# Rebuilding the head of a Hyena-and-pooling block: filter network ahead of x, transposes four tiles at a time, norms on GpSimd, quarter 0 in the common order

## Chip, cores, metric

One Trainium2 chip, 8 cores, each with one batch element and its own copy of the weights; there is no exchange between cores. The metric is device microseconds of the slowest core. The engines are PE (TensorE), PEld (its weight loads), DVE (VectorE), ACT (ScalarE), POOL (GpSimd) and SP (SyncE); a "q" behind a name is that engine's queue issuing a transfer.

## What is computed

x is (8, 2048, 1024) fp32. Cut to what matters:

```python
h = rms_norm(x, g_norm)                          # x / sqrt(mean(x^2) + eps) * g, per token
proj = h @ w_in + b_in                           # hy_in (3 x 1024), hy_z, pl_in, pl_z, two gates
uc = centred_short_conv(hy_in, conv_w, conv_b)   # 3 taps along the sequence
x0, x1, v = split(uc)
# implicit filters: three sine layers of width 64 over 33 position features
h3 = sin(fr*(sin(fr*(sin(fr*(z @ w1 + b1)) @ w2 + b2)) @ w3 + b3))
k = (h3 @ w4) * exp(-t * deltas)                 # forward and backward filter, 1024 channels each
v = bidir_long_conv(v * x1, k_fwd, k_bwd, d)     # length 2048, by a Fourier transform
out_h = (v * x0 * silu(hy_z)) @ w_hyena_out
out_p = (multiscale_pool_mixer(pl_in) * silu(pl_z)) @ w_pool_out
merged = sigmoid(g0) * out_h + sigmoid(g1) * out_p
out = rms_norm(x + merged @ w_out, g_final)
```

## The kernel before

Every engine has its own program, written out by hand, with semaphores between them; nothing reorders it. Each core works in this order.

**The head.** SP loads 16 tiles of x (128 tokens by 1024, fp32). ACT squares and sums each tile (`square`), takes the root (`std`), DVE the reciprocal (`rstd`); tiles are scaled to bf16 (`norm`), the even ones on DVE, the odd ones on ACT. PE transposes each scaled tile in 8 matmuls against the identity (`transpose_x`), and DVE multiplies each transposed tile by g while it copies it from PSUM to hT, reordering the tokens in groups of four (`gain`, one tensor_tensor per tile). hT (channels on partitions, 2048 tokens) is the input of every projection. In between run the first two layers of the filter network. A layer has two pages (512 columns each): a matmul in fp32 (`filt` in the PE program), the argument with its bias (`filt_arg`, ACT), a range reduction in two instructions (`filt`, DVE) and the sine (`filt_sin`, ACT). The third layer has four pages, steps 4 to 7: its weights stand twice side by side, so that the result appears on both halves of the partitions. Its first two matmuls come behind the transposes and the rest inside quarter 0. `first_words` (ACT) and `net_words` (DVE) split the result into bf16 words in HA and HB, in which the filter matmul takes it; `weight_words` (DVE) does the same with w4.

**Four quarters**, q = 0 to 3, 256 channels each. A quarter projects x1 and v for two chunks of 128 channels (`u_proj(q, cc, w)`: 4 groups of 8 matmuls of 512 columns), makes the filter of 16 time chunks (`time_filter`, three matmuls each; `decay` on ACT gives the factor, `filter_evac` on DVE multiplies), runs the short convolution (`u_evac`, `u_center` on ACT, `u_conv`, `u_product` on DVE), projects x0 (`x0_proj`), transposes the product (`u_transpose`), and then does eight transform halves (`cosines`, `sines`, with the pooling branch in between) and the inverse (`inverse`). The next quarter's `u_proj` follows the inverse directly. Quarters 1 to 3 have one common order; quarter 0 has one of its own (the `if q == 0` branches in the PE, ACT and DVE programs), because there the third layer is not done when the projections start: three projections come first, then four filters, and so on, and the pooling weights (`pool_weight`) come after the first cosines and not before.

**The tail** computes gates, both output projections and the last norm. The change doesn't touch it.

**Queues.** SP: hyena_d, ident, g_norm, x 0 to 5, w4's first quarter, x 6 to 15, five small parameter tables, deltas, transform tables. ACT's own queue: zT, three weights and the bias of the network (`ld_f1`, 5 x 16). POOL: after the skip term's words, the weights w_u (after x 9), w_x, w_pool_in.

What orders the head on DVE, quoted since a sentence doesn't say it:

```python
            for p in range(8):
                if p >= 4:
                    rstd(2 * p, 2 * p + 2)
                norm(2 * p)
                if p:
                    gain(2 * p - 2)
                    gain(2 * p - 1)
```

Of the kernel before, what the change touches and what calls it, by code (L numbers as in the profile page):

```python
# [12 lines left out]
ALU = mybir.AluOpType  # L13
# [85 lines left out]
def build_program():  # L99
# [20 lines left out]
    pbs_d = din("pool_bs", [128, 16])  # L120
# [7 lines left out]
    negt_d = din("negt", [128, 16])  # L128
# [9 lines left out]
    with ExitStack() as st:  # L138
# [3 lines left out]
        def sem(name):  # L142
# [30 lines left out]
        ld_par, ld_n, ld_f1, ld_w4, ld_d, ld_dlt, ld_wu, ld_wx, ld_band, ld_pw, ld_wl, ld_wz, ld_gf = (  # L173
            sem(n) for n in ("ld_par", "ld_n", "ld_f1", "ld_w4", "ld_d", "ld_dlt", "ld_wu", "ld_wx", "ld_band", "ld_pw", "ld_wl",
# [76 lines left out]
        hC = PW[:, 6144:10240].bitcast(F32)  # L251
# [5 lines left out]
        steps = ([(0, fw1_sb, zT, p, 66, hA, p) for p in range(2)] + [(1, fw2_sb, hA, p, 128, hB, p) for p in range(2)] +  # L257
                 [(2, fw3_sb[:, 128 * (tb % 2):128 * (tb % 2 + 1)], hB, tb // 2, 128, hC, tb) for tb in range(4)])
# [13 lines left out]


# [129 lines left out]
        def sync_program(e):  # L403
            e.dma_start(out=dsf[0:65, :], in_=hd_d.partition_broadcast(65)[:, 0, :]).then_inc(ld_d, 16)
            for o, i in ((ident, ident_d), (gn_sb, gn_d)):
                e.dma_start(out=o[:, :], in_=i).then_inc(ld_n, 16)
            for a in range(16):
                e.dma_start(out=xs(a), in_=x_d[a * 128:(a + 1) * 128, :]).then_inc(ld_x[a], 16)
                if a == 5:
                    e.dma_start(out=w4q, in_=fw4_d[:, 0:512]).then_inc(ld_w4, 16)  # L410
            for o, i in ((bin_sb, bin_d), (cw_sb, cw_d), (cb_sb, cb_d), (negt_sb, negt_d), (pbs_sb, pbs_d)):
                e.dma_start(out=o[:, :], in_=i).then_inc(ld_par, 16)
            for q in range(4):
# [15 lines left out]
                for hs in range(8 * q, 8 * q + 8):  # L429
                    if q == 0 and hs == 0:  # L430
                        e.wait_ge(x_nd, 6)
                        e.wait_ge(x_na, 5)
# [43 lines left out]
        def pe_program(e):  # L476
# [6 lines left out]
            def filt(fs):  # L483
                li, wsb, src, p, kdim, _, _ = steps[fs]
                if fs == 0:
                    e.wait_ge(ld_f1, 80)
# [4 lines left out]
                e.matmul(fps(fs), lhsT=wsb[0:kdim, :], rhs=src[0:kdim, p * 512:(p + 1) * 512],  # L491
                         start=True, stop=True).then_inc(f_mm, 1)

            def transpose_x(a):
                if a == 0:
                    e.wait_ge(ld_n, 32)
                e.wait_ge(x_na if a % 2 else x_nd, a // 2 + 1)
                if a >= 4:
                    e.wait_ge(h_ok, a - 3)
                for j in range(8):  # L500
                    t = e.transpose(out=bank_bf(a % 4)[:, j * 128:(j + 1) * 128], in_=xn(a)[:, j * 128:(j + 1) * 128],
                                    identity=ident[:, :])
# [1244 lines left out]
```

## Time and profile before

| | us |
|---|---|
| median of 3 runs | 1016.67 (1015.76 to 1018.24) |
| profiled execution, first to last instruction on the slowest core | 1016.0 |
| the other cores in it | 1011.6 to 1015.8 |
| busy: PE / DVE / ACT / POOL | 944.6 / 683.3 / 442.4 / 74.3 |
| granted TensorE clock, mean | 0.977 |

The profiled execution's own time is not given beside its span; the span is 0.67 under the median. The trace is of core 0. A row of the timeline reads: start, duration from the first to the last of the merged instructions, engine, line of the kernel, operation, what it writes and reads, count, and in brackets how long the engine stood idle before it and what ended that. A row of the groups gives count, busy us, mean ns of one. "PEclk" is the clock granted to TensorE as a share of 2.4 GHz.

### The profile page before, as it was taken

The page shows a single profiled execution, that of the slowest core. Times are in us where ns is not written, and L with a number is a line of the kernel's source. Part 1 is how long each engine was busy: PE and PEld are TensorE (multiplying, and loading weights), DVE is VectorE, ACT ScalarE, POOL GpSimd, SP SyncE. Part 2 cuts the span into 40 slices and gives each one's busy share as a digit, 9 for nine tenths or more (in the row PEclk, how much of TensorE's full clock was granted, in tenths as well). Part 3 has the DMA queues.
Part 4 walks back from the last instruction along what each step waited for, and adds up shares of the span by engine and source line. Part 5 has one row for each costly group of instructions (what it writes and reads, how often), then busy time and mean ns, then how long its engine had stood idle before and what let it go on. Part 6 is the DMA issues. An engine that isn't in the chain of part 4 may idle for free.

```text
span 1016.0 us, 15730 instructions; the slowest of 8 cores (1011.6 to 1016.0 us)
## 1 busy us (share of the span) xinstructions
PE 944.6 (93%) x5600; PEld 539.7 (53%) x5600; DVE 683.3 (67%) x815; ACT 442.4 (44%) x665; POOL 74.3 (7%) x107
## 2 busy tenths in 40 slices
PE   2589699999999999999999999999899999999996
PEld 0444378634468753457864446875344444444442
DVE  2969679996869997777999686999511121121476
ACT  4877543525763441774352585254112112122233
POOL 3100000000000000000000000000000002333200
PEclk9699799999999999999999999999999999999999
DMA  8901231186141067332118621107993217032298
GB/s 265 236 27 22 41 84 43 40 225 145 22 83 43 22 173 167 85 39 72 42 47 219 145 34 50 43 22 190 216 263 56 42 22 145 1 42 42 46 274 260
DMA packets 34228, 102.50 MB, mean 101 GB/s; under 512 B 3747, under 2 KB 5605, under 8 KB 32104
## 3 DMA queue, kind: packets, MB, share of 16 engines
q1 hardware_dynamic: 20670, 77.40, 25.4%
q0 software_dynamic: 12896, 23.60, 16.4%
q8 instruction: 46, 0.75, 0.3%
q10 hardware_dynamic: 586, 0.50, 0.2%
q14 instruction: 30, 0.25, 0.1%
HBM read 109.35 MB, written 15.73 MB: 123 GB/s over the span
## 4 chain that ended last, share of the span: by engine, by line
PE 61%; DVE 18%; issue 10%; ACT 6%; DMA 4%; DVEq 0%; ACTq 0%; SPq 0%
PE ps L480 59%; DMA out<-s_PW 3%; DVE s_AR L1332 3%; DVE s_AR L1478 2%; DVE s_AR L1447 2%; DVE s_AR L1322 1%; DMA s_AR<-filt_w 1%; ACT s_AR L985 1%; DVE s_AR L1458 1%; DVE s_AR L1470 1%; PE ps L491 1%; DVE s_AR L1460 1%; ACT s_AR L878 1%; DVE s_AR L1469 1%; DVE s_AR L1349 1%
## 5 line engine op out<-in xcount | busy, mean ns | idle before, releaser
L480 PE MATMUL ps<-s_AR 128*128 128x256 bf16 (+1 forms) x2304 | 353.0, 311 | 15.7 <-DVE s_AR L1478 9.8
L480 PEld LDWEIGHTS ps<-s_AR 128*128 128x128 bf16 x2304 | 226.4, 99 | 131.0 <-issue 23.9
L480 PE MATMUL ps<-s_HT,s_AR 128*128 128x512 bf16 x1024 | 232.7, 379 | 2.6 <-ACT s_AR L958 1.4
L480 PE MATMUL ps<-s_HT,s_PW 128*128 128x512 bf16 x768 | 170.0, 379 | 0.3 <-DVE s_AR L1322 0.3
L480 PEld LDWEIGHTS ps<-s_HT,s_AR 128*128 128x128 bf16 x1024 | 99.8, 98 | 125.4 <-issue 6.2
L480 PEld LDWEIGHTS ps<-s_HT,s_PW 128*128 128x128 bf16 x768 | 74.9, 98 | 86.4 <-issue 0.8
L1332 DVE SCALAR_TENSOR_TENSOR s_AR<-s_AR,s_cw 128x1536 f32<-128x1536 f32 x80 | 99.1, 1280 | 28.6 <-ACT s_AR L1016 15.2
L1554 DVE TENSOR_TENSOR s_AR<-ps,s_AR 128x512 bf16<-128x512 f32 x32 | 22.1, 691 | 89.7 <-PE ps L480 89.7
L1561 DVE TENSOR_TENSOR s_AR<-ps,s_AR 128x512 f32<-128x512 f32 x32 | 22.1, 691 | 88.5 <-PE ps L480 88.5
L1322 DVE TENSOR_TENSOR s_AR<-ps,s_AR 128x512 bf16<-128x512 f32 x64 | 41.4, 689 | 29.5 <-PE ps L480 29.4
L1199 ACT ACTIVATE s_AR<-ps,s_bin 128x512 f32<-128x512 f32 x32 | 22.0, 687 | 88.6 <-DVE s_AR L1561 78.3
L480 PE MATMUL ps<-s_PW,s_AR 128*128 128x512 bf16 x256 | 59.8, 379 | 0.0
L480 PE MATMUL ps<-s_pt,s_HT 128*128 128x256 bf16 x512 | 59.2, 273 | 0.0
L1191 ACT ACTIVATE s_AR<-ps,s_bin 128x512 f32<-128x512 f32 x32 | 21.9, 687 | 80.2 <-DVE s_AR L1554 78.2
L480 PEld LDWEIGHTS ps<-s_pt,s_HT 128*128 128x128 bf16 x512 | 50.1, 98 | 7.5
L480 PE MATMUL ps<-s_WB,s_HA 128*128 128x512 bf16 x128 | 39.3, 389 | 4.6 <-DVE s_AR L1322 4.4
L1680 POOL TENSOR_TENSOR s_AR<-s_AR 128x512 bf16<-128x512 f32 x32 | 36.9, 1154 | 73.0 <-DVE s_AR L1561 73.0
L1098 ACT ACTIVATE s_PW<-ps,s_bin 128x512 f32<-128x512 f32 x32 | 21.7, 688 | 47.2 <-DVE s_PW L1488 26.6
L1056 ACT ACTIVATE s_AR<-ps 128x1024 f32<-128x1024 f32 x16 | 16.4, 1025 | 59.2 <-PE ps L480 32.9
L480 PEld LDWEIGHTS ps<-s_PW,s_AR 128*128 128x128 bf16 x256 | 25.0, 98 | 30.2
L1478 DVE TENSOR_TENSOR s_AR<-s_AR 128x512 bf16<-128x512 f32 x64 | 39.9, 686 | 1.7
L1045 ACT ACTIVATE s_AR<-ps 128x1024 f32<-128x1024 f32 x16 | 16.4, 1024 | 54.3 <-PE ps L480 54.3
(127 smaller groups left out, 1045.1 us busy)
## 6 DMA issues: line engine op xcount, KB each, us to landing
s_AR<-ftab SPq DMA_DIRECT2D x32, 512.0 KB, 4.0
s_AR<-itab SPq DMA_DIRECT2D x16, 1024.0 KB, 13.0
s_AR<-x SPq DMA_DIRECT2D x16, 512.0 KB, 16.2
s_PW<-x SPq DMA_DIRECT2D x16, 512.0 KB, 8.6
out<-s_PW SPq DMA_DIRECT2D x15, 512.0 KB, 7.4
s_PW<-w_in POOLq DMA_DIRECT2D x12, 512.0 KB, 9.8
s_AR<-w_in POOLq DMA_DIRECT2D x8, 512.0 KB, 16.8
yhs<-s_AR SPq DMA_DIRECT2D x4, 1024.0 KB, 6.6
```

What stands on the lines that cost most here:

```text
L480: last = e.matmul(out, lhsT=l, rhs=r, start=(start and i == 0), stop=(stop and i == len(pairs) - 1))
L1045: e.activation(out=X3[:, 0:4, 0:256], in_=ps[:, 1024:2048].rearrange("p (s c) -> p s c", s=4), func=AF.Copy).then_inc(kx_c, 1)
L1098: e.activation(out=sz(n), in_=pbank(k), func=AF.Silu, bias=bin_sb[:, 40 + dc:41 + dc], scale=1.0).then_inc(p_sz, 1)
L1191: e.activation(out=tms(n), in_=bank(2 * (n % 4) + 1), func=AF.Sigmoid, bias=bin_sb[:, 56 + n // 4:57 + n // 4], scale=1.0).then_inc(g_sg, 1)
L1199: e.activation(out=tms(n), in_=bank(2 * (n % 4) + 1), func=AF.Sigmoid, bias=bin_sb[:, 48 + n // 4:49 + n // 4], scale=1.0).then_inc(h_sg, 1)
L1322: e.tensor_tensor(out=KU[:, 0:2, ch, :], in0=bank(4 + ch % 4).rearrange("p (s c) -> p s c", s=2), in1=dec(n).unsqueeze(1).to_broadcast([12 ...
L1332: e.scalar_tensor_tensor(out=dst, in0=src, scalar=w, in1=dst, op0=ALU.mult, op1=ALU.add).then_inc(done, 1)
L1447: e.tensor_tensor(out=M3, in0=Z3[:, :, 256:512], in1=Z3[:, :, 0:256], op=ALU.mult).then_inc(pm, 1)
L1478: e.tensor_tensor(out=Yv[:, fc, y0:y0 + 2, :], in0=a, in1=b, op=op).then_inc(ly, 1)
L1554: e.tensor_tensor(out=mg(n // 4)[:, (n % 4) * 512:(n % 4 + 1) * 512], in0=bank(2 * (n % 4)), in1=tms(n), op=ALU.mult).then_inc(g_m1, 1)
L1561: e.tensor_tensor(out=tmt(n), in0=bank(2 * (n % 4)), in1=tms(n), op=ALU.mult).then_inc(h_tp, 1)
L1680: e.tensor_tensor(out=mg(n // 4)[:, ts], in0=tmt(n), in1=mg(n // 4)[:, ts], op=ALU.add).then_inc(h_mg, 1)
```

## The change

- **Loads.** The network's weights are one tensor (`filt_w`, 128x384, third layer no longer doubled), all small tables are one (`par`, 128x204). SP issues `filt_w`, `par`, `zT` first, then x; ACT issues none. x comes from a second copy in HBM, `x_tiles`, whose tokens are already in the order of hT. The residual still reads x.
- **Network.** Three layers of two pages, six steps, all ahead of x. DVE makes three bf16 words of the third layer (`word`), and eight transfers on SP put them into HA and HB (semaphore `h_wd`).
- **Norms.** Squares of tiles 0 to 3 on DVE (scalar_tensor_tensor with a sum), the others on ACT. Scaling: 14 tiles on POOL, tiles 3 and 15 on DVE. `normed(e, a)` waits for all tiles up to a. Eight buffers for scaled tiles in place of four.
- **Transposes.** `transpose_x(b)` takes four tiles: for each of four banks, 8 transposes (two channel chunks of four tiles). `gain(b, js)` is then one tensor_scalar of 512 contiguous tokens per channel chunk.
- **Quarter 0** runs in the common order. Its first projection is cut into two token halves (`u_first`), the first half ahead of tiles 8 to 15. The first four filters use banks 0 to 3. w_u and w_v have a semaphore each, and w_v's first load is issued after norm 8.

```diff
+            e.dma_start(out=fw_sb, in_=fw_d).then_inc(ld_f1, 16)
+            e.dma_start(out=par[:, :], in_=par_d).then_inc(ld_f1, 16)
+            e.dma_start(out=zT[0:66, :], in_=zT_d).then_inc(ld_f1, 16)
             for a in range(16):
-                e.dma_start(out=xs(a), in_=x_d[a * 128:(a + 1) * 128, :]).then_inc(ld_x[a], 16)
+                e.dma_start(out=xs(a), in_=xp_d[a * 128:(a + 1) * 128, :]).then_inc(ld_x[a], 16)
...
+            for t, words, ready in (((HA[0:64, :], HB[64:128, :]), word[0], 5), ((HA[64:128, :],), word[1], 7),
+                                    ((HB[0:64, :],), word[2], 8)):
+                e.wait_ge(h_lo, ready)
...
+            def transpose_x(b):
+                if b == 0:
+                    e.wait_ge(ld_n, 16)
+                normed(e, 4 * b + 3)
+                for i in range(4):
+                    if b:
+                        e.wait_ge(h_ok, 8 * (b - 1) + 2 * i + 2)
+                    for jk in range(8):
+                        j = 2 * i + jk // 4
+                        t = e.transpose(out=bank_bf(i)[:, 128 * jk:128 * (jk + 1)],
+                                        in_=xn(4 * b + jk % 4)[:, j * 128:(j + 1) * 128], identity=ident[:, :])
+                    t.then_inc(x_tr, 1)
...
+            def u_first(half):
+                if half:
+                    e.wait_ge(h_ok, 32)
+                else:
+                    e.wait_ge(ld_wu, 16)
+                    e.wait_ge(f_arg, 6)
+                    e.wait_ge(h_ok, 16)
+                for r in range(4):
+                    m = group(bank(4 + r)[:, 256 * half:256 * (half + 1)],
+                              [(wu[:, 0, 0, j, :], hTr[:, j, r, 8 * half:8 * (half + 1)]) for j in range(8)])
...
-            for a in range(16):
-                transpose_x(a)
-            filt(4)
-            filt(5)
+            transpose_x(0)
+            transpose_x(1)
+            u_first(0)
+            transpose_x(2)
+            transpose_x(3)
...
+            def gain(b, js):
+                for j in js:
+                    e.wait_ge(x_tr, 4 * b + j // 2 + 1)
+                    e.tensor_scalar(out=hT[:, j, 512 * b:512 * (b + 1)], in0=bank_bf(j // 2)[:, 512 * (j % 2):512 * (j % 2 + 1)],
+                                    scalar1=gn_sb[:, j:j + 1], scalar2=None, op0=ALU.mult).then_inc(h_ok, 1)
...
+            net_words(0)
+            net_words(1)
+            rstd(0, 4)
+            norm(3)
+            rstd(4, 6)
+            rstd(6, 8)
             weight_words(0)
-            e.wait_ge(ld_n, 32)
-            rstd(0, 8)
...
+            gain(0, range(8))
+            rstd(8, 10)
+            gain(1, range(8))
+            rstd(10, 12)
+            rstd(12, 14)
+            gain(2, range(4))
+            rstd(14, 16)
+            norm(15)
+            gain(2, range(4, 8))
+            gain(3, range(8))
...
+            def norm(a):
+                e.wait_ge(x_rstd, max(a // 2, 1))
+                if a >= 8:
+                    e.wait_ge(x_tr, 4 * (a // 4 - 1))
+                e.tensor_scalar(out=xn(a), in0=xs(a), scalar1=rs_sb[:, a:a + 1], scalar2=None, op0=ALU.mult).then_inc(x_np, 1)
...
+            e.wait_ge(ld_x[5], 16)
+            load_u(0, 0)
+            for a in (0, 1, 2, 4, 5, 6, 7, 8, 9, 10, 11, 12, 13, 14):
+                norm(a)
+                if a == 8:
+                    load_u(0, 1)
```

**The order on PE**, from the start to the first filters (s_ident: transposes; s_HT,s_AR: projections of u; s_WB: filters). Before:

```order
L491 MATMUL ps<-s_PW,s_AR 128x512 x4
L501 MATMUL ps<-s_ident,s_AR 128x128 x128
L491 MATMUL ps<-s_PW,s_AR 128x512 x2
L480 MATMUL ps<-s_HT,s_AR 128x512 x8
L491 MATMUL ps<-s_PW,s_AR 128x512 x2
L480 MATMUL ps<-s_HT,s_AR 128x512 x88
L480 MATMUL ps<-s_WB,s_HA 128x512 x2
```

and in the changed kernel:

```order
L498 MATMUL ps<-s_PW,s_AR 128x512 x6
L510 MATMUL ps<-s_ident,s_AR 128x128 x64
L486 MATMUL ps<-s_HT,s_AR 128x256 x32
L510 MATMUL ps<-s_ident,s_AR 128x128 x64
L486 MATMUL ps<-s_HT,s_AR 128x256 x32
L486 MATMUL ps<-s_WB,s_HA 128x512 x2
```

The network's matmuls all stand ahead of the transposes, half a projection stands between the transposes, and the filters follow after one projection in place of three.

**The order on DVE** in the changed kernel, from the reciprocal of tiles 0 to 3 to the last gain (L1221 reciprocal, L1227 norm, L1197 to L1208 the weight words, L1233 gains):

```order
L1221 RECIPROCAL s_rs<-s_rs 128x4
L1227 TENSOR_SCALAR s_AR<-s_AR,s_rs 128x1024
L1221 RECIPROCAL s_rs<-s_rs 128x2 x2
L1197 TENSOR_TENSOR s_AR<-s_AR 128x256
L1208 TENSOR_TENSOR s_WB<-s_AR,s_WB 64x512
L1233 TENSOR_SCALAR s_HT<-ps,s_par 128x512 x8
L1221 RECIPROCAL s_rs<-s_rs 128x2
L1233 TENSOR_SCALAR s_HT<-ps,s_par 128x512 x8
L1221 RECIPROCAL s_rs<-s_rs 128x2 x2
L1233 TENSOR_SCALAR s_HT<-ps,s_par 128x512 x4
```

Each later reciprocal stands behind a block of gains; GpSimd's norms of the tiles in question wait for it.

**The order on POOL** in the changed kernel, behind the skip term:

```order
L1545 DMA s_AR<-w_in 128x2x1024
L1551 TENSOR_SCALAR s_AR<-s_AR,s_rs 128x1024 x8
L1545 DMA s_AR<-w_in 128x2x1024
L1551 TENSOR_SCALAR s_AR<-s_AR,s_rs 128x1024 x6
L1559 DMA s_PW<-w_in 128x2x1024
```

Before, no arithmetic stood there: the four weight loads were issued in a row.

## Rows read from the trace of the kernel before

**Rows 1.** Windows by stage, core 0: start:end, length, busy us (count) by engine, clock, DMA, GB/s.
```profile
56.48:119.12 62.64, 51.32 (x245) 22.77 (x245) 47.75 (x68) 48.34 (x78) 2.28 (x5) 0.95 0.12 18
119.12:237.05 117.93, 115.00 (x804) 78.59 (x805) 102.47 (x114) 43.19 (x59) 3.79 (x9) 0.97 0.41 97
237.05:287.42 50.37, 48.93 (x257) 23.67 (x256) 36.13 (x45) 39.21 (x61) 1.63 (x4) 1.00 0.33 75
287.42:401.87 114.45, 111.23 (x791) 75.84 (x789) 102.39 (x114) 42.44 (x59) 3.79 (x9) 0.99 0.40 96
```

**Rows 2.** Timeline: weight words, reciprocal, one tile's transposes, last gains, one projection.
```profile
26.43 0.42 DVE L1263 TENSOR_TENSOR s_AR<-s_AR 128x256 f32<-128x256 f32 x1
...
30.15 0.20 DVE L1279 RECIPROCAL s_rs<-s_rs 128x8 f32<-128x8 f32 x1
...
45.40 1.01 PE L501 MATMUL ps<-s_ident,s_AR 128*128 128x128 bf16 x8 [0.39 <-DVE s_AR L1286]
...
51.73 4.61 DVE L1291 TENSOR_TENSOR s_HT<-ps,s_gn 128x1024 bf16<-128x1024 bf16 x4
...
237.05 7.07 PE L480 MATMUL ps<-s_HT,s_AR 128*128 128x512 bf16 x32
```

**Rows 3.** Timeline of the start, first loads and first layer of the network.
```profile
1.06 0.44 SPq L404 DMA_DIRECT2D s_AR<-hyena_d  x1
...
6.84 1.03 POOL L1628 CAST s_dsk<-s_AR 65x1024 bf16<-65x1024 f32 x1 [4.31 <-DMA s_AR<-hyena_d]
...
8.55 1.28 ACT L878 ACT_TABLE_LOAD   x1 [8.55 <-DMA s_AR<-x]
...
12.76 3.75 PE L491 MATMUL ps<-s_PW,s_AR 66*128 66x512 f32 x4 [12.76 <-DMA s_AR<-filt_w]
...
14.96 0.78 ACT L859 ACTIVATE s_PW<-ps,s_fbf 128x512 f32<-128x512 f32 x1 [1.65 <-PE ps L491]
15.84 0.43 DVE L1238 TENSOR_SCALAR s_PW<-s_PW 128x512 f32<-128x512 f32 x1 [1.03 <-ACT s_PW L859]
16.38 0.69 DVE L1241 SCALAR_TENSOR_TENSOR s_PW<-s_PW 128x512 f32<-128x512 f32 x1
...
19.57 1.13 ACT L866 ACTIVATE s_PW<-s_PW 128x512 f32<-128x512 f32 x2
```

**Rows 4.** Groups by form on DVE: names, shapes, count, busy us, mean ns, idle.
```profile
L1322 DVE TENSOR_TENSOR s_AR<-ps,s_AR 128x512 bf16<-128x512 f32 x64 | 41.4, 689 | 29.5 <-PE ps L480 29.4
L1587 DVE SCALAR_TENSOR_TENSOR s_PW<-s_PW,s_rs,s_AR 128x1024 f32<-128x1024 f32 x15 | 19.3, 1284 | 1.9 <-DVE s_rs L1582 0.5
L1291 DVE TENSOR_TENSOR s_HT<-ps,s_gn 128x1024 bf16<-128x1024 bf16 x16 | 18.7, 1214 | 0.6 <-PE ps L501 0.6
L1238 DVE TENSOR_SCALAR s_PW<-s_PW 128x512 f32<-128x512 f32 x8 | 3.4, 423 | 7.1 <-ACT s_PW L859 7.1
L1249 DVE TENSOR_TENSOR s_PW<-s_PW,s_HA 128x512 f32<-128x512 f32 x4 | 2.7, 682 | 2.3 <-ACT s_HB L872 2.3
L1267 DVE CAST s_WB<-s_AR 128x512 bf16<-128x512 f32 x4 | 1.8, 446 | 0.4
```

**Rows 5.** Groups by form on POOL, whole span.
```profile
L1680 POOL TENSOR_TENSOR s_AR<-s_AR 128x512 bf16<-128x512 f32 x32 | 36.9, 1154 | 73.0 <-DVE s_AR L1561 73.0
...
L1630 POOL TENSOR_TENSOR s_AR<-s_AR,s_dsk 65x1024 f32<-65x1024 f32 x1 | 2.1, 2118 | 0.1
...
L1628 POOL CAST s_dsk<-s_AR 65x1024 bf16<-65x1024 f32 x1 | 1.0, 1033 | 4.3 <-DMA s_AR<-hyena_d 4.3
```

**Rows 6.** Windows where the granted clock (first number after POOL's) is low, and after.
```profile
42.00:48.00 6.00, 3.33 (x28) 2.64 (x29) 5.51 (x8) 5.55 (x11) 0.00 (x0) 0.50 1.05 171
...
106.00:110.00 4.00, 3.77 (x10) 1.39 (x11) 3.16 (x6) 0.00 (x0) 0.00 (x0) 0.57 0.00 0
110.00:114.00 4.00, 4.00 (x31) 2.17 (x29) 1.84 (x3) 3.02 (x7) 0.00 (x0) 1.00 0.00 0
```

More of the change, by code:

```diff
@@ L557, in x0_proj @@
                         e.wait_ge(ld_wx, 32 * (q + 1))
[L558 to L562 removed]
+                        e.wait_ge(k_ev, 16 * (q + 1))
                     if cc == 1:
@@ new lines, in pe_program @@
+            transpose_x(0)
[3 more added lines that the diff above has]
+            transpose_x(3)
+            for q in range(4):
+                if q:
+                    u_proj(q, 0, 0)
+                else:
+                    u_first(1)
+                for ch in range(8):
+                    time_filter(q, ch)
+                u_proj(q, 0, 1)
+                for ch in range(8, 16):
+                    time_filter(q, ch)
+                u_proj(q, 1, 0)
+                u_proj(q, 1, 1)
+                x0_proj(q, 0, range(1))
+                u_transpose(q, 0)
+                x0_proj(q, 0, range(1, 4))
+                u_transpose(q, 1)
+                pool_weight(q)
@@ new lines, in act_program @@
+                for ch in range(8):
+                    decay(q, ch)
+                u_evac(q, 0, 0)
+                u_center(q, 0, 0)
+                for ch in range(8, 16):
+                    decay(q, ch)
+                u_evac(q, 0, 1)
+                u_center(q, 0, 1)
+                for ch in range(8, 16):
+                    negate(q, ch)
+                u_evac(q, 1, 0)
+                u_center(q, 1, 0)
+                u_last(q)
+                x_evac(q, 0, range(1))
+                u_copy(q, 0)
@@ L1275, in weight_words, with square @@
                                 op=ALU.subtract).then_inc(w_sp, 1)
+            def square(a):
+                e.wait_ge(ld_x[a], 16)
+                if a:
+                    e.wait_ge(x_sd, a)
+                e.scalar_tensor_tensor(out=junk_d, in0=xs(a), scalar=1.0, in1=xs(a), op0=ALU.mult, op1=ALU.mult,
+                                       accum_out=ss_sb[:, a:a + 1]).then_inc(x_sd, 1)
             def rstd(a, b):
-                e.wait_ge(x_std, max(a // 2 - 2, 1))
+                e.wait_ge(x_std, max(a // 2, 1))
@@ new lines, in dve_program @@
+            filt(0)
+            filt(1)
+            square(0)
+            filt(2)
+            square(1)
+            filt(3)
+            square(2)
+            filt(4)
+            filt(5)
+            square(3)
+            net_words(0)
[4 more added lines that the diff above has]
+            rstd(6, 8)
+            weight_words(0)
+            gain(0, range(8))
+            rstd(8, 10)
+            gain(1, range(8))
+            rstd(10, 12)
```

415 lines of the change are left out of this document (123 added, 292 removed).

## The prediction, made before the changed kernel ran

> **What bounds the kernel now.** I read the windows by stage first, then the timeline of the first 60 us, then the groups by form. The windows compare quarter 0 with a later one, cut where quarter 0's first input projection starts (56.48), where each first cosine transform starts (119.12, 287.42) and where the next quarter's first projection starts (237.05, 401.87) [rows 1]. Quarter 0 lasts 62.64 + 117.93 = 180.57 us, quarter 1 50.37 + 114.45 = 164.82. TensorE is busy 48.93 of the 50.37 us and 111.23 of the 114.45, but in quarter 0 only 51.32 of 62.64. So later quarters are bound by TensorE, and quarter 0 has 15.75 us more than that bound asks. Ahead of 56.48 lies the head: the first two layers of the filter network, the scaling and transposing of x, and the gains. There VectorE is the engine everyone waits for: its last four gains run from 51.73 to 56.34 [rows 2], and TensorE's transposes run at the low clock, 8 in 1.01 us [rows 2].
>
> So the question has two halves: at what time S does u_first(1), quarter 0's first piece of work in the common order, start; and how long is the quarter from there?
>
> **The quarter from S.** The new order is that of the later quarters, with half of the first projection already done. A projection is 32 matmuls in 7.07 us [rows 2], so half is 3.5. From S to quarter 1's first projection I take 164.82 - 3.5 = 161.3 us. Before it came at 237.05; hence gain = 237.05 - 161.3 - S = 75.75 - S. Everything behind moves with it. What could uncover something: ScalarE's decays wait for the norm of tile 13 and are ready before S (below); weights w_x are issued by GpSimd after its last norm (about 54), and are wanted some 35 us later; the eight transfers of filter words are issued from 30 to 33 and wanted at S. I cost these at nothing, TensorE's 3.5 us and the whole gain stage being their cover. Bounds of the quarter: at best 161.3, at worst its old 180.57 - 3.5 = 177.1.
>
> **The head, step by step.** *Start.* Before, the network's five loads on ScalarE's queue shared the transfers with x, and TensorE first ran at 12.76. The first load of SyncE's queue (hyena_d, 260 KB, issued 1.06) was usable at 6.84 [rows 3], 5.8 us later. Now the three loads (560 KB) head that queue; the last is issued at about 1.9, so I start at 7.0. Bounds: 6.3 (as fast as hyena_d, hardly later) and 12.6 (as now).
>
> *Network.* A layer's chain for one page is: matmul 1.87 and 0.33 to ScalarE (12.76 to 14.96 holds both), argument 0.78, VectorE 1.23 (15.84 to 17.07), sine 0.6 (two in 1.13) and some 0.2 back: some 5.2 us with small gaps [rows 3]. ScalarE now has no square in front, so its table load, 1.28, falls into the first layer; three squares on VectorE come between. A square there I price by the scalar_tensor_tensor of 1024 elements, 1.28 [rows 4]. Placed in order: arguments 10.6 and 11.4, first sine done 13.4, second layer's sines 19.2 and 21.3, third layer's matmuls done 21.3 and 23.4, argument 5 at 24.5, ScalarE's square 4 to 25.7, sines done 26.4 and 27.0; VectorE's square 3 ends 27.2. The word splits are 2 x (two casts of 0.45 and two subtractions of 0.68, with gaps 2.6) [rows 4]: VectorE reaches the reciprocal at 32.4. Before, it stood at 30.15. So the network, moved ahead, eats the 5.6 us of earlier start and more.
>
> *Norms.* These leave ScalarE and VectorE for GpSimd, 14 of 16. No row has this form there. Nearest: GpSimd's CAST of 1024 fp32 elements to bf16, one source, 1.03 us; the two-source one, 2.12; a two-source one of 512 elements, 1.15, or 2.31 per 1024 [rows 5]. A norm has one tensor source, fp32 in, bf16 out, so I take 1.1 a piece and keep 1.03 and 2.31 as ends. Norms 0 to 2 from 32.7 to 36.0, VectorE's norm 3 meanwhile.
>
> *Gains.* 32 tensor_scalar of 512 elements replace 16 tensor_tensor of 1024 (1.21 each). Source is PSUM in bf16. No row has that; nearest by operation is tensor_scalar 128x512 fp32, 0.42; by source, 0.69. But the 0.69 rows all have two tensors, and two tensors in SBUF take the same 0.68 [rows 4]: the source seems to matter little, one tensor instead of two a lot. I take 0.42, start to start 0.35, and keep 0.69 (0.60) as the end. A block of eight then costs 2.8 instead of 4.8.
>
> The Trainium skill, page "VectorE: DVE Perf Modes", section "The perf-mode tier table", caps tensor_scalar at two elements per cycle with PSUM, and says that tensor_tensor gets one. By it the sum is the same; no row here shows a tensor_scalar out of PSUM.
>
> *Placement.* Weight words, 26.43 to 30.05 before [rows 2], now 33.8 to 37.4. Transposes of block 0 (32, cold, 1.01 per 8) 36.1 to 40.2; gains 0 follow at their pace, done 41.0. Norms 4 to 7 done 40.4; block 1 40.5 to 44.6, gains 1 done 45.3. Norm 10 waits for a reciprocal that stands behind gains 1: norms 10 to 13 run 45.5 to 49.9. u_first(0) starts 45.4: 32 matmuls of 256 columns, 7 us at the low clock, 3.5 at the high. After transposes the clock is at 1.2 GHz (0.50 in 42 to 48 [rows 6]); a dense stretch brings it back within some 4 us (0.57 in 106 to 110, 1.00 in 110 to 114 [rows 6]), so 5.6, to 51.0. Block 2 51.0 to 53.4, its first four gains 53.0, reciprocal, norm 14 on GpSimd 53.3 to 54.4, block 3 54.5 to 56.9, last gains 57.8. **S = 57.9**.
>
> **Sum.** S comes 1.4 us after the old 56.48; half a projection is saved, -3.5; the quarter's excess goes, -15.75. Together -17.85. The profiled execution spans 1016.0 us, 0.67 under the median of the three runs. 1016.0 - 17.85 = 998.2 and 0.67 on top: **999 us**. The head by itself gains nothing; the order of quarter 0 brings it all.
>
> **Rivals.**
> - *The gains run at the two-tensor rate.* Each block takes 4.8; gains 0 end 42.2, gains 1 47.2, S = 64.5: 6.6 later, 1005.4. For: all PSUM rows of VectorE read 0.69. Against: the SBUF comparison above.
> - *Norms at a two-source price, 2.1.* Norms 7 end 47.6, u_first(0) 52.7 to 58.3, norm 14 63.3, S = 66.8: 1007.7. With both, S = 71: 1012.
> - *GpSimd becomes the bound, slower.* With price p, its 14 norms, one DMA issue and block 3 with the last gains end at 32.7 + 14p + 0.8 + 3.5 = 37.0 + 14p. Equal at p = 2.77; slower by over 0.3% (3 us, about what a measurement of this kernel can tell from no change) from p = 2.99; at 3.2 it is 1022.7. Place: x_np, on which transposes 2 and 3, the decays and all filter evacuations wait. For: 2.31 per 1024 is seen, and VectorE works beside it. Against: its one-source rows are 1.03.
> - *The loads are not earlier.* Network from 12.6: S = 63.5, 1004.4.
> - *The change does not do what it says:* quarter 0's excess is not its order, so it keeps its length: -3.5 + 1.4, 1014.6. For: 6 of the 15.75 us are busy time, not idle. Against: that busy time is two more fp32 matmuls and matmuls at the low clock (0.95 against 1.00 [rows 1]), which idle gaps bring.
>
> The Trainium skill, "GPSIMD Engine Reference", section "1. Specifications", says that GpSimd shares its SBUF interface with VectorE and contends with its two-input or two-port instructions. That speaks against this change: norms 0 to 7 run beside weight words. Whether the trace agrees is unclear: 2.31 against 2.12 per 1024 is 9%. The slower rival is this rule taken far.
>
> **How the numbers follow.** Forecast (998 to 1000.5 in itself) 0.55; gains 0.13; norms 0.12; both 0.05; late loads 0.06; quarter keeps its length 0.05; GpSimd bound 0.04. Range: down to 994 (start 6.3, no table load in the chain, 1.4 for hops I rounded up, the clock high earlier), up to 1009, which leaves out both-slow, the kept length and the GpSimd bound, 0.14. Faster by over 0.3%: all but the last two, 0.91; within 0.3%: 0.05; slower: 0.04.
>
> **What would show it.** First matmul at 7; third layer's sines done by 27; reciprocal of tiles 0 to 3 near 32.4; GpSimd rows of 1.0 to 1.2 us; gains of 0.42; u_first(1) at 58; the first cosines at S + 47, against 119.12; quarter 0's projection of quarter 1 at 219; later quarters unchanged at 164.8. Wrong if norms read over 2, if gains read 0.69, or if quarter 0's length from S is over 165.

## The result, and the profile after

The changed kernel takes **1026.61 us** (median of 5 runs, 1025.28 at the lowest) beside 1016.67 for the kernel before on the same chip: a ratio of 1.0093, 95% interval 1.0077 to 1.0108. By the ratio it is slower by about 9.5 us, where 999 us and a gain of 18 were forecast; the range, 994 to 1009, does not hold it. One profiled execution below, that of e1_imm, was disturbed: only the durations of its GpSimd rows are read, not its times of start.

**By stages.** These are windows of the changed kernel's trace, core 7, span 1023.7 us (start:end, length, TensorE's busy us, granted clock, DMA share, GB/s). The cuts are the first matmul, the first reciprocal, u_first(0), u_first(1), the first cosines, and quarter 1's first projection.

```profile
7.33:35.68 28.35, 11.94 (x12) 1.00 1.00 305
35.68:61.81 26.13, 6.94 (x64) 0.82 0.27 55
61.81:82.77 20.96, 11.11 (x97) 0.74 0.52 127
...
82.77:131.63 48.86, 47.22 (x256) 0.96 0.24 42
131.63:244.33 112.70, 109.54 (x790) 1.00 0.38 97
```

The last two rows are quarter 0 from S. They add up to 161.56 us, where the prediction took 161.3, and TensorE is busy 156.8 of them: the new order of quarter 0 does what was forecast. (The first cosines come at S + 48.9, not S + 47, and the stretch behind them is as much shorter than [rows 1] has it for quarter 1: 112.70 for 114.45.) But S is 82.77 instead of 57.9. The first three rows show where that is: they last 28.35, 26.13 and 20.96 us, against 25.4, 13.0 and 12.5 in the prediction. Put into its formula, 1016.0 - 75.75 + 82.77 = 1023.0, beside a span of 1023.7. The forecast took a span of 998.2: of the 25.5 us between the two spans, S holds 24.9, and most of that lies between the first reciprocal and S. (The median lies 2.9 us over the profiled core's span, where the prediction added 0.67; these 2.2 us are not in the head.)

**The head.** This is the timeline of the same core: start, length, engine, line, what it works on, and in brackets its idle time and what ended it.

```profile
7.33 3.75 PE L498 MATMUL ps<-s_PW,s_AR 66*128 66x512 f32 x4 [7.33 <-DMA s_PW<-zT]
...
12.44 2.42 DVE L1174 SCALAR_TENSOR_TENSOR s_PW<-s_PW 128x512 f32<-128x512 f32 x1
...
17.39 3.14 DVE L1215 SCALAR_TENSOR_TENSOR s_PW<-s_AR 128x1024 bf16<-128x1024 f32 x1
...
20.98 0.69 DVE L1174 SCALAR_TENSOR_TENSOR s_PW<-s_PW 128x512 f32<-128x512 f32 x1
21.59 1.22 DVE L1215 SCALAR_TENSOR_TENSOR s_PW<-s_AR 128x1024 bf16<-128x1024 f32 x1
...
35.68 0.17 DVE L1221 RECIPROCAL s_rs<-s_rs 128x4 f32<-128x4 f32 x1
...
46.84 3.37 DVE L1233 TENSOR_SCALAR s_HT<-ps,s_par 128x512 bf16<-128x512 bf16 x8 [4.29 <-PE ps L510]
...
71.89 3.11 DVE L1227 TENSOR_SCALAR s_AR<-s_AR,s_rs 128x1024 bf16<-128x1024 f32 x1 [0.18 <-DVE s_rs L1221]
...
12.19 2.12 POOL L1567 TENSOR_TENSOR s_AR<-s_AR,s_dsk 65x1024 f32<-65x1024 f32 x1
...
17.07 2.38 POOL L1575 TENSOR_TENSOR s_dsk<-s_AR,s_dsk 1x1024 bf16<-1x1024 f32 x1
...
36.04 23.53 POOL L1551 TENSOR_SCALAR s_AR<-s_AR,s_rs 128x1024 bf16<-128x1024 f32 x8 [15.01 <-DVE s_rs L1221]
...
60.34 17.37 POOL L1551 TENSOR_SCALAR s_AR<-s_AR,s_rs 128x1024 bf16<-128x1024 f32 x6
...
45.73 3.37 PE L510 MATMUL ps<-s_ident,s_AR 128*128 128x128 bf16 x32 [18.76 <-POOL s_AR L1551]
57.11 3.57 PE L510 MATMUL ps<-s_ident,s_AR 128*128 128x128 bf16 x32 [8.01 <-POOL s_AR L1551]
61.81 5.59 PE L486 MATMUL ps<-s_HT,s_AR 128*128 128x256 bf16 x32 [1.13 <-DVE s_HT L1233]
69.27 1.95 PE L510 MATMUL ps<-s_ident,s_AR 128*128 128x128 bf16 x32 [1.86 <-POOL s_AR L1551]
78.06 3.57 PE L510 MATMUL ps<-s_ident,s_AR 128*128 128x128 bf16 x32 [6.85 <-POOL s_AR L1551]
82.77 5.36 PE L486 MATMUL ps<-s_HT,s_AR 128*128 128x256 bf16 x32 [1.13 <-DVE s_HT L1233]
```

Two things are to be seen. First, all four blocks of transposes wait for GpSimd: 18.76 + 8.01 + 1.86 + 6.85 = 35.5 us, of which the first 8.7, up to the reciprocal at 35.68, are still the network's. GpSimd's norms follow one another, 8 in 23.53 us, 2.94 from start to start, and where each was priced at 1.1. From 36 to 78 us it has no gap but the load at 59.5: GpSimd is the bound of the head. Second, many of VectorE's rows are long where GpSimd works beside them. The scalar_tensor_tensor of 512 elements takes 2.42 us at 12.44 and 0.69 at 20.98; the square of 1024 elements 3.14 at 17.39 and 1.22 at 21.59; norm 15, at 71.89, 3.11, where norm 3, which started 0.08 us ahead of GpSimd's first norm, took 0.75. GpSimd's row of 17.07 is the last of the skip term's, which end at 19.45.

The groups of the same trace, 0 to 90 us (count, busy us, mean ns, idle and what ended it):

```profile
L1551 POOL TENSOR_SCALAR s_AR<-s_AR,s_rs 128x1024 bf16<-128x1024 f32 x14 | 40.9, 2934 | 15.1 <-DVE s_rs L1221 15.0
L1233 DVE TENSOR_SCALAR s_HT<-ps,s_par 128x512 bf16<-128x512 bf16 x32 | 13.5, 477 | 23.0 <-PE ps L510 23.0
```

The gains wait 23.0 us for transposes, and have a mean of 0.48: of the two prices between which the prediction chose, 0.42 and 0.69, they are near the first.

A sign of the second effect stood in the trace of the kernel before, and was not used. Its network started when the skip term's GpSimd work was all but over, with one overlap (timeline of before, core 0):

```profile
12.73 2.03 DVE L1229 TENSOR_SCALAR s_fbf<-s_fb 128x3 f32<-128x3 f32 x1 [11.54 <-DMA s_AR<-filt_w]
...
12.61 2.12 POOL L1638 TENSOR_TENSOR s_dsk<-s_AR,s_dsk 1x1024 bf16<-1x1024 f32 x1
```

Three elements a partition take VectorE 2.03 us there, as long as GpSimd's instruction beside it; in the changed kernel the same operation stands at 7.30, with GpSimd idle, and takes 0.23.

### The profile page after: what moved, and what is told of

It reads as the page before. It is cut to its first block, busy times and chain, and to the rows that moved or that the text cites. A ratio compares the mean times of both kernels' runs of the same rounds, so it can differ in the third digit from the quotient of the medians.

```text
span 1023.7 us, 15756 instructions; the slowest of 8 cores (1019.5 to 1023.7 us)
## 1 busy us (share of the span) xinstructions
PE 943.3 (92%) x5628; PEld 542.4 (53%) x5628; DVE 680.9 (67%) x823; ACT 422.9 (41%) x638; POOL 115.5 (11%) x121
## 4 chain that ended last, share of the span: by engine, by line
PE 64%; DVE 19%; issue 10%; POOL 3%; ACT 3%; DMA 1%; DVEq 0%; ACTq 0%; SPq 0%; POOLq 0%
PE ps L486 62%; POOL s_AR L1551 3%; DVE s_AR L1283 3%; DVE s_AR L1429 2%; DVE s_AR L1398 2%; DVE s_AR L1273 1%; DVE s_AR L1409 1%; DVE s_AR L1421 1%; DVE s_AR L1411 1%; DVE s_AR L1420 1%; ACT s_AR L959 1%; DVE s_AR L1300 1%; DVE s_AR L1389 1%; PE ps L571 1%; DVE s_AR L1388 1%
## 5 line engine op out<-in xcount | busy, mean ns | idle before, releaser
L486 PE MATMUL ps<-s_HT,s_AR 128*128 128x512 bf16 (+1 forms) x1056 | 236.0, 377 | 3.3 <-DVE s_HT L1233 2.3
L486 PEld LDWEIGHTS ps<-s_HT,s_AR 128*128 128x128 bf16 x1056 | 105.0, 100 | 123.5 <-issue 4.3
L1283 DVE SCALAR_TENSOR_TENSOR s_AR<-s_AR,s_par 128x1536 f32<-128x1536 f32 x80 | 99.1, 1280 | 25.0 <-ACT s_AR L990 13.7
L1132 ACT ACTIVATE s_AR<-ps,s_par 128x512 f32<-128x512 f32 x32 | 22.0, 687 | 88.6 <-DVE s_AR L1493 78.3
L1124 ACT ACTIVATE s_AR<-ps,s_par 128x512 f32<-128x512 f32 x32 | 22.0, 687 | 80.1 <-DVE s_AR L1486 78.3
L932 ACT ACTIVATE s_AR<-ps,s_par 128x512 f32<-128x512 f32 x48 | 31.9, 684 | 32.3 <-PE ps L486 32.0
L510 PE MATMUL ps<-s_ident,s_AR 128*128 128x128 bf16 x128 | 12.5, 285 | 35.5 <-POOL s_AR L1551 35.5
L1551 POOL TENSOR_SCALAR s_AR<-s_AR,s_rs 128x1024 bf16<-128x1024 f32 x14 | 40.9, 2934 | 15.1 <-DVE s_rs L1221 15.0
L1072 ACT ACTIVATE s_PW<-ps,s_par 128x512 f32<-128x512 f32 x32 | 21.7, 687 | 47.8 <-DVE s_PW L1439 25.8
L1030 ACT ACTIVATE s_AR<-ps 128x1024 f32<-128x1024 f32 x16 | 16.4, 1024 | 60.2 <-DVE s_AR L1429 35.4
```

Of the source, the lines that this page charges most:

```text
L486: last = e.matmul(out, lhsT=l, rhs=r, start=(start and i == 0), stop=(stop and i == len(pairs) - 1))
L932: e.activation(out=prow(pb, r), in_=bank(4 + r if n < 4 else r), func=AF.Identity, bias=bin_sb[:, chunk:chunk + 1], scale=1.0).then_inc(u_ ...
L1072: e.activation(out=sz(n), in_=pbank(k), func=AF.Silu, bias=bin_sb[:, 40 + dc:41 + dc], scale=1.0).then_inc(p_sz, 1)
L1124: e.activation(out=tms(n), in_=bank(2 * (n % 4) + 1), func=AF.Sigmoid, bias=bin_sb[:, 56 + n // 4:57 + n // 4], scale=1.0).then_inc(g_sg, 1)
L1132: e.activation(out=tms(n), in_=bank(2 * (n % 4) + 1), func=AF.Sigmoid, bias=bin_sb[:, 48 + n // 4:49 + n // 4], scale=1.0).then_inc(h_sg, 1)
L1283: e.scalar_tensor_tensor(out=dst, in0=src, scalar=w, in1=dst, op0=ALU.mult, op1=ALU.add).then_inc(done, 1)
```

## The experiments

All are edits of the changed kernel. "S" is the start of u_first(1) on the profiled core.

**e1_imm: is it the scalar from a tensor?** GpSimd's norm multiplies by a constant.

```diff
-e.tensor_scalar(out=xn(a), in0=xs(a), scalar1=rs_sb[:, a:a + 1], scalar2=None, op0=ALU.mult)
+e.tensor_scalar(out=xn(a), in0=xs(a), scalar1=1.0, scalar2=None, op0=ALU.mult)
```

> Leaves out the scaling of 14 tiles: GpSimd's norm multiplies by the constant 1.0 in place of the tile's scalar from SBUF. Theory 1 (the price of 2.83 us is that of a tensor_scalar whose scalar is read from SBUF): rows of 1.0 to 1.2 us, u_first(1) at 61 to 63, 1003 to 1006 us. Theory 2 (a tensor_scalar costs 2.8 on GpSimd whatever its scalar, or contention with VectorE makes it so): rows stay at 2.8 to 2.9, 1026 us.

Measured: 1026.54 us, ratio 1.0092 (1.0072 to 1.0112). Its GpSimd group:

```profile
L1551 POOL TENSOR_SCALAR s_AR<-s_AR 128x1024 bf16<-128x1024 f32 x14 | 39.3, 2836 | 15.1 <-DVE s_rs L1221 15.0
```

A norm still costs 2.84 us in the mean (2.77 in the median, for 2.83 in the changed kernel). The scalar from a tensor is not the reason.

**e2_two: the same norm as a tensor_tensor,** its scalar broadcast along the row.

```diff
-e.tensor_scalar(out=xn(a), in0=xs(a), scalar1=rs_sb[:, a:a + 1], scalar2=None, op0=ALU.mult)
+e.tensor_tensor(out=xn(a), in0=xs(a), in1=rs_sb[:, a:a + 1].to_broadcast([128, 1024]), op=ALU.mult)
```

> Same result as the changed kernel, norm on GpSimd as a tensor_tensor with the tile's scalar broadcast along the row. Theory 1 and 2a (the form makes the price): rows at the two-source price seen before, 2.1 to 2.3 us; 14 x 0.6 = 8.4 us less in the chain, 1018 us. Theory 2b (contention or the 128 partitions make it): 2.8 or more, 1026 us or slower.

Measured: 1018.37 us, ratio 1.0012 (1.0000 to 1.0023), S = 75.57. GpSimd's group, and three rows of the timeline:

```profile
L1551 POOL TENSOR_TENSOR s_AR<-s_AR,s_rs 128x1024 bf16<-128x1024 f32 x14 | 27.9, 2019 | 20.5 <-DVE s_rs L1221 20.5
...
37.20 2.49 DVE L1227 TENSOR_SCALAR s_AR<-s_AR,s_rs 128x1024 bf16<-128x1024 f32 x1
...
39.74 1.97 DVE L1197 TENSOR_TENSOR s_AR<-s_AR 128x256 f32<-128x256 f32 x1
...
52.65 3.23 DVE L1233 TENSOR_SCALAR s_HT<-ps,s_par 128x512 bf16<-128x512 bf16 x8
```

On GpSimd the form with two sources is the cheaper one, 2.02 against 2.93, and it gives back 8.2 us, as theories 1 and 2a had it. But VectorE pays for it: a subtraction of 256 elements, 0.42 us before [rows 2], takes 1.97, about as long as a GpSimd instruction, and the weight words take 12.9 us (39.74 to 52.62) where 3.6 were expected. The gains at 52.65 are as fast as ever. This was the rival at "a two-source price, 2.1", for which the prediction had S = 66.8 and 1007.7. Of the 8.8 us by which S is later, 1.2 are the start (8.23 for 7.0), 3.3 the network (28.7 for 25.4) and the rest comes behind the reciprocal, where the slowed weight words hold up the gains.

**e7_cast: the price that the prediction took.** GpSimd's norms become plain copies.

```diff
-e.tensor_scalar(out=xn(a), in0=xs(a), scalar1=rs_sb[:, a:a + 1], scalar2=None, op0=ALU.mult)
+e.tensor_copy(out=xn(a), in_=xs(a))
```

> The changed kernel with GpSimd's 14 norms as plain copies (fp32 to bf16), which leaves out the scaling of 14 of the 16 tiles of x. It puts in the chip what the prediction took for a norm: the price of GpSimd's CAST. Theory (the price of a norm is the mis-sized term, the rest of the placement is right): rows of 1.03 to 1.3 us, first reciprocal still near 35.7 because the skip term still slows the network, S at 57.9 + 3.3 = 61.2, time about 1002. Rival (GpSimd beside VectorE is slow for any instruction, or the transposes wait for something else too): rows over 2 us, S over 70, time over 1011.

Measured: 1010.44 us, ratio 0.9930 (0.9915 to 0.9945), S = 67.01. Both expectations missed in part: the rows are as the theory said, S is between the two. The group, and the timeline of VectorE and TensorE:

```profile
L1551 POOL CAST s_AR<-s_AR 128x1024 bf16<-128x1024 f32 x14 | 15.9, 1172 | 23.2 <-DVE s_rs L1221 23.2
...
36.51 0.17 DVE L1221 RECIPROCAL s_rs<-s_rs 128x4 f32<-128x4 f32 x1
...
39.49 1.25 DVE L1198 TENSOR_TENSOR s_AR<-s_AR 128x256 f32<-128x256 f32 x1
...
46.20 3.23 DVE L1233 TENSOR_SCALAR s_HT<-ps,s_par 128x512 bf16<-128x512 bf16 x8
...
52.77 5.32 PE L486 MATMUL ps<-s_HT,s_AR 128*128 128x256 bf16 x32 [2.27 <-DVE s_HT L1233]
```

This splits the miss. Against the changed kernel, the cheaper instruction (1.17 instead of 2.93) moves S by 82.77 - 67.01 = 15.8 us (16.3 in the mean of the eight cores). The 9.1 us that are left against 57.9 are, in order: first matmul 1.4 later (8.36 for 7.0); network 2.75 longer (28.15 for 25.4); reciprocal to u_first(0) 3.3 longer (16.26 for 13.0), with the weight words at 7.7 us (38.45 to 46.17); u_first(0) to S 1.7 longer (14.24 for 12.5). The first block's gains start when the weight words end.

**e3_skiplate and e10_cast_skiplate: the skip term away from the network.** Its five GpSimd instructions go behind the first pool loads, in the changed kernel and in e7_cast.

```diff
 (GpSimd's program, ahead of the norms)
-            skip_first()
-            skip_rest()
...
             load_pool_in(0)
+            skip_first()
+            skip_rest()
```

> GpSimd's five instructions on the skip term (7 us) are moved from the start to behind its weight loads. Theory (they slow VectorE's steps of the network, 2.42 us where 0.69 is usual, 3.14 where 1.22): network's VectorE rows back at 0.42 and 0.69, the reciprocal of tiles 0 to 3 at 32 to 33 in place of 35.7, everything 3 us earlier, 1023 to 1024 us. Rival (the DMA writes of x or something else slow them): rows stay long, 1026.6 us.

> As the kernel with GpSimd's norms as plain copies (the scaling of 14 tiles of x left out), with the skip term's GpSimd instructions moved behind the first pool loads as well. Theory (of what that kernel misses against the forecast, 4.1 us come from the skip term beside the network and 3.5 to 4.1 from the norms beside the weight words): first reciprocal at 33.7 to 34.3, the weight words still over 7 us, S at 64 to 65, time 1007.5 to 1008.5. Rival (the weight words' slowing is what counts and the skip term's delay is absorbed): reciprocal earlier, S unchanged at 67, time 1010.

Measured: e3_skiplate 1022.2 us, ratio 1.0051 (1.0031 to 1.0071), 4.4 us less than the change as it is; e10_cast_skiplate 1007.12, ratio 0.9897 (0.9877 to 0.9918), 3.3 less than e7_cast, with S = 64.48. In both the times are a little under what was expected. In e3_skiplate the reciprocal, at 33.99, is later than the 32 to 33 expected, because this core starts at 9.29; in e10_cast_skiplate, at 32.78, it is earlier than 33.7, from a start at 7.82, and the weight words take 7.7 us there. The timeline of e3_skiplate:

```profile
14.19 0.69 DVE L1174 SCALAR_TENSOR_TENSOR s_PW<-s_PW 128x512 f32<-128x512 f32 x1
...
15.94 1.22 DVE L1215 SCALAR_TENSOR_TENSOR s_PW<-s_AR 128x1024 bf16<-128x1024 f32 x1
...
33.99 0.17 DVE L1221 RECIPROCAL s_rs<-s_rs 128x4 f32<-128x4 f32 x1
```

VectorE's rows are back at 0.69 and 1.22. The network, from the first matmul (9.29 on this core) to the reciprocal, takes 24.7 us, against 28.35. In the five profiled cores with the late skip term and this order of the network it is 24.6 to 25.3, in four with the early one (the change, e2_two, e4_dve, e7_cast) 28.15 to 28.9: some 3.6 us, and the prediction's 25.4 was the figure without contention. The loads of x run in e3_skiplate as in the change, and VectorE's rows are short, so the rival, that the transfers slow them, falls.

**e4_dve: no norm on GpSimd.** All 16 on VectorE, each block's norms ahead of its gains; the reciprocals of tiles 10 to 15 move ahead with them.

```diff
             rstd(0, 4)
-            norm(3)
+            for a in range(4):
+                norm(a)
             rstd(4, 6)
             rstd(6, 8)
+            for a in range(4, 8):
+                norm(a)
             weight_words(0)
             gain(0, range(8))
...
-            for a in (0, 1, 2, 4, 5, 6, 7, 8, 9, 10, 11, 12, 13, 14):   (GpSimd's)
-                norm(a)
```

> All 16 norms on VectorE at 0.75 us, none on GpSimd; the rest as in the changed kernel. Theory (only the GpSimd price was mis-sized; the quarter from u_first(1) on is 163.3 us long wherever it starts): u_first(1) at 62 to 65, 1003 to 1006 us. Rival (an early quarter 0 meets another wait, for a weight or a filter word, or VectorE becomes the bound): u_first(1) early but the quarter longer than 164, or u_first(1) after 70; 1010 us or slower.

Measured: 1008.38 us, ratio 0.9919 (0.9899 to 0.9938), a little over the expected 1003 to 1006, with S = 66.88 where 62 to 65 was expected. Timeline:

```profile
38.58 0.17 DVE L1219 RECIPROCAL s_rs<-s_rs 128x4 f32<-128x4 f32 x1
38.85 2.74 DVE L1225 TENSOR_SCALAR s_AR<-s_AR,s_rs 128x1024 bf16<-128x1024 f32 x4
```

Four norms take VectorE 2.74 us, less than one takes GpSimd. With VectorE doing 14 norms more, the kernel is 18.2 us faster than the change, and faster than the kernel before. The reciprocal is late by the skip term (the network took 28.9) and by this core's late start, 9.66.

**e5_dve_late, e6_gain_tt, e8_words_late, e9_best: what is left of the head.** On e4_dve, e5_dve_late adds the late skip term and puts the weight words behind the last gain. The other three start from it:

```diff
 e6_gain_tt (a gain):
-e.tensor_scalar(out=..., in0=..., scalar1=gn_sb[:, j:j + 1], scalar2=None, op0=ALU.mult)
+e.tensor_tensor(out=..., in0=..., in1=gn_sb[:, j:j + 1].to_broadcast([128, 512]), op=ALU.mult)
 e8_words_late (norms of tiles 12 to 15 on ScalarE; VectorE's order):
-            net_words(0)
-            net_words(1)
             rstd(0, 4)
...
+            net_words(0)
             rstd(12, 14)
             rstd(14, 16)
+            net_words(1)
             gain(2, range(8))
 e9_best (norms of tiles 12 to 15 on ScalarE; GpSimd waits for the weight words ahead of the skip term):
             for a in range(8, 12):
                 norm(a)
             rstd(12, 14)
             rstd(14, 16)
+            weight_words(0)
             gain(2, range(8))
             gain(3, range(8))
-            weight_words(0)
```

> All 16 norms on VectorE, the skip term's GpSimd instructions behind the first pool loads, the weight words behind the last gain. Theory (the skip term costs the network some 4 us, and the weight words stood in the chain of VectorE for 3.4): reciprocal near 34, S near 60, time 1016.0 - 75.75 + 60 = 1000.3 in the trace, median about 1001. Rival (TensorE's transposes and half projection bound the head by then, or filter words late): S no earlier than 64, 1005 or more.

> As the kernel with all norms on VectorE, late skip term and late weight words, but the 32 gains are tensor_tensor with the gain column broadcast along the row. Theory (the gain term of the prediction, 0.42 with one tensor against 0.69 with two): rows of 0.69, a block of eight 4.8 us instead of 3.3, S later by 3 to 6 us, so 4 to 5 us over that kernel's time. Rival (TensorE's transposes pace the gains): S moves by under 1 us.

> On top of that kernel: the splits of the filter network's output (5.3 us of VectorE ahead of the first reciprocal) go behind block 1's gains, beside the first half projection, and the norms of tiles 12 to 15 go to ScalarE. Theory (VectorE's chain ahead of the first norm is the head's bound): first norm near 30.5, S near 58, time about 998.5. Rival (ScalarE's chain of squares or the transfer of the filter words becomes the bound): S as before or the first filter matmul waits for the words, 1001 or more.

> Norms of tiles 0 to 11 on VectorE and 12 to 15 on ScalarE, no norm on GpSimd; the weight words after block 1's gains, beside the first half projection, where no GpSimd instruction runs; the skip term's GpSimd instructions after the weight words, beside the last gains. Theory: the reciprocal at 34, weight words 3.4 to 3.6 us, S at 59 to 60.5, no wait of the first filter matmul, trace 1016.0 - 75.75 + S = 999.3 to 1000.8, median about 1000.5. Rival (the skip term beside the gains and beside ScalarE's and VectorE's first filter work costs as much as elsewhere): gains over 0.5 each or evacuations over 1 us, 1004 or more.

| kernel | median us | ratio to before, 95% interval | S, profiled core |
|---|---|---|---|
| e5_dve_late | 1004.36 | 0.9868 (0.9853 to 0.9883) | 60.21 |
| e6_gain_tt | 1011.04 | 0.9937 (0.9924 to 0.9951) | 70.15 |
| e8_words_late | 1009.16 | 0.9920 (0.9906 to 0.9933) | 59.55 |
| e9_best | 1002.03 | 0.9849 (0.9835 to 0.9863) | 60.08 |

In e5_dve_late S is where it was expected, and the time 3.4 us over it. Its timeline shows what was late next: the weight words, now beside the moved skip term, end at 67.9, and the first filter matmul waits for them.

```profile
60.21 3.65 PE L484 MATMUL ps<-s_HT,s_AR 128*128 128x256 bf16 x32 [2.53 <-DVE s_HT L1231]
68.04 0.59 PE L484 MATMUL ps<-s_WB,s_HA 128*128 128x512 bf16 x2 [4.17 <-DVE s_WB L1206]
...
64.15 2.42 DVE L1201 TENSOR_TENSOR s_AR<-s_AR,s_WB 128x512 f32<-128x512 f32 x1
```

In e8_words_late the first filter matmul starts 10.1 us after S, against 7.8. The weight words, from 59.3 to 69.3 beside the skip term, are one cause. A second stands in two more rows of its timeline:

```profile
63.24 1.28 ACT L916 ACT_TABLE_LOAD   x1 [8.71 <-DMA s_PD<-deltas]
...
69.66 0.46 PE L486 MATMUL ps<-s_WB,s_HA 128*128 128x512 bf16 x1 [4.79 <-ACT s_AR L936]
```

SyncE issues the table `deltas` behind the filter words. With the filter network's split moved back, that was at 56.48, where it was 39.69 in e5_dve_late. ScalarE's decays waited for it until 63.24, and its copies of the projection (L936), which come behind them, are what the first filter matmul waited for last on this core. (On six of the eight cores that row names the weight words, on two ScalarE.) The length from S is 165.8 to 170.9 us on the eight cores, in the mean 4.7 more than in e5_dve_late, and the time is 4.8 us over e5_dve_late's. The shorter chain ahead of the first norm did come (reciprocal at 30.97), but S is only 0.7 earlier for it. The forecast of 998.5 failed, like the change under study, on neighbours that it had not looked at: the skip term, and a table in SyncE's queue. e9_best moves both parties apart: weight words where GpSimd is idle, the skip term beside the gains. Reciprocal and S came as expected (34.10 and 60.08), the median 1.5 us over the 1000.5. Its timeline:

```profile
49.13 0.40 DVE L1201 TENSOR_TENSOR s_AR<-s_AR 128x256 f32<-128x256 f32 x1
...
53.57 6.36 DVE L1237 TENSOR_SCALAR s_HT<-ps,s_par 128x512 bf16<-128x512 bf16 x16 [1.05 <-PE ps L510]
...
54.73 2.12 POOL L1574 TENSOR_TENSOR s_AR<-s_AR,s_dsk 65x1024 f32<-65x1024 f32 x1
...
60.08 6.51 PE L486 MATMUL ps<-s_HT,s_AR 128*128 128x256 bf16 x32 [2.53 <-DVE s_HT L1237]
```

The 16 gains beside the skip term take 6.36 us, 0.40 each, as without it (8 in 3.22). Nothing waits for weight words. This is the fastest version found, 24.6 us under the change and 14.7 under the kernel before on its chip. Of the change it keeps all but the norms on GpSimd and the places of the weight words and the skip term.

e6_gain_tt asks what a gain costs with two tensors. Its group of gains, then that of e5_dve_late, both 30 to 72 us:

```profile
L1231 DVE TENSOR_TENSOR s_HT<-ps,s_par 128x512 bf16<-128x512 bf16 x32 | 19.4, 675 | 0.0
```

```profile
L1231 DVE TENSOR_SCALAR s_HT<-ps,s_par 128x512 bf16<-128x512 bf16 x32 | 12.8, 474 | 0.0
```

The form with one tensor saves 0.20 of 0.675 us each, some 1.6 per block of eight. S is 9.9 us later, where 3 to 6 were expected, and the medians are 6.7 apart, where 4 to 5 were. That is not all the gains: in e6_gain_tt the norms of tiles 12 to 15 came to run beside the skip term (4 in 7.53 us for 2.74). The gain term is confirmed, the size of its effect on the time only roughly.

## Why the prediction was wrong

**The quarter from S: right.** 161.56 us for 161.3. On the eight cores of the changed kernel it is 159.9 to 162.2. In e4_dve, e5_dve_late, e7_cast and e9_best most cores lie between 159.9 and 164.4, and the highest are e5_dve_late's, up to 167.5, where the wait for weight words is in it. (e8_words_late, with its two waits, is outside this: up to 170.9.) What follows quarter 0 varies too, by some 4 us between cores (775.4 to 779.7 in the kernels compared), and in e9_best's profiled core the one made up for the other. So the formula gives the span to within 2.7 us in these five kernels (e5_dve_late: 1000.5 for 1003.1), not better. That the order of quarter 0 is what gains was not tried alone, with the old head. It rests on this length, read on eight cores each of the change and of those four experiments, with S between 57 and 84.

**The start: nearly right.** 7.33 on the profiled core for 7.0. Over cores and kernels it is 6.7 to 9.7, and the slowest core sets the time, so 8 would have been fairer.

**The network: the step that "eats the 5.6 us of earlier start and more" missed a neighbour.** 28.35 us for 25.4. The durations, taken from [rows 3] and [rows 4], are those of a VectorE alone. The change moves the network forward onto the skip term, which had run ahead of it. The prediction counted what each engine issues, and not what runs beside it at the new time. e3_skiplate measures this at 3.5 us of S in the mean of eight cores, and 4.4 us of the kernel's time.

**The norms: the step that failed.** "I take 1.1 a piece and keep 1.03 and 2.31 as ends": the measured 2.93 lies outside both ends, and "norms read over 2" was the prediction's own sign of being wrong. The nearest row by number of sources was a CAST, and a CAST multiplies nothing. On GpSimd the arithmetic form with one tensor is dearer than the one with two, so neither end bounded it. e7_cast shows what this is worth, 15.8 us of S. e1_imm excludes the scalar's source, and the median of 2.83 in the same places where a tensor_tensor has 1.90 and a CAST 1.04 says that it is the form and not the neighbour. Why GpSimd takes longer for this form stays open.

**The weight words.** 5.8 us for 3.6 in the changed kernel, hidden there behind the slower norms; 7.7 in e7_cast and 12.9 in e2_two, where they are on the path. The prediction saw that "norms 0 to 7 run beside weight words" and put no price on it.

**The gains: right in kind, a little short.** 0.48 each, 0.41 from start to start, where 0.42 and 0.35 were taken: 3.4 us a block for 2.8. The rival at 0.69 falls.

**The rivals.** "GpSimd becomes the bound, slower" is what happened, through x_np as it said. Its own formula, 37.0 + 14 p with p = 2.93, gives S = 78.0, or 1018.9 us; the 4.8 us of S that are missing are the later start of the norms (36.0 for 32.7) and the stretch from GpSimd's last norm to S (5.1 for 3.5). It was given 0.04, because "its one-source rows are 1.03". That argument carried the prediction, and one row of a different operation is too little for it.

The prediction weighed a sentence of the Trainium skill, "GPSIMD Engine Reference", section "1. Specifications", on the SBUF interface that GpSimd shares with VectorE, and left it without a price. The trace agrees with that sentence: VectorE's rows with two inputs in SBUF go from 0.69 to 2.42, and the gains, with their tensor in PSUM, are not slowed (6.36 us for 16). Rows with one input in SBUF are slowed too (norm 15, 3.11 for 0.75); in which mode they ran, no trace shows. The same page of the Trainium skill, section "4.1 Engine selection", calls GpSimd roughly line-rate for one input. The rows agree for a copy (1.04 us for 1024 elements, where VectorE's cast of 512 takes 0.45 [rows 4]) and disagree for a tensor_scalar, 2.83; here the measurement decides.

## What to carry to other kernels

Price an instruction on another engine by a row of the same operation on that engine; where there is none, the bounds have to be wide, and the rival in which that engine becomes the bound has to be priced by them, not by the nearest row. Before moving work earlier, list what runs beside it at the new time on VectorE and GpSimd: their costs are not independent. Moving work later has a risk of its own: what stands behind it in a queue moves with it, as the table `deltas` did in e8_words_late. If GpSimd work must be placed, put it beside VectorE instructions that read PSUM, not beside those with two tensors in SBUF or with fp32 tensors of one source.

## What the hardware showed that was not expected

- GpSimd, 128x1024 fp32 to bf16: CAST 1.04 us, tensor_tensor with a broadcast second operand 1.90, tensor_scalar 2.83, and 2.77 with a constant (medians of 14 each; the means, with the neighbour's share, are 1.17, 2.02, 2.93 and 2.84). VectorE does four such tensor_scalars in 2.74 us.
- In e2_two and e7_cast most of VectorE's instructions on SBUF take about as long as the GpSimd instruction beside them: the subtraction of 256 elements, 0.42 alone, took 1.11 and 1.25 beside CASTs, and 1.97 and 2.11 beside the tensor_tensor of 2.02. Not all: one cast of 512 elements stayed at 0.40 and 0.41. Beside the tensor_scalars of 2.83 the same two subtractions took 1.20 and 0.41 and all the weight words 5.8 us, less than beside the shorter forms. What decides which row waits was not tried. GpSimd loses little: its CASTs 1.26 instead of 1.04, its tensor_scalar up to 3.39 instead of 2.83.
- Not everything on VectorE is slowed: gains from PSUM are not, with 8 in 3.2 to 3.4 us beside any of these.
